# A hybrid conv, SSM and MoE layer on one core: earlier zero rows, later expert loads, finer waits, spread scans and column strips

## The edit

The zeros are written right after the load of the SSM's output, as whole rows of 2048 from a buffer at another place, and ScalarE waits for them ahead of its first copy of that output. Expert pieces 4 to 7 wait for the first gather. The first `w_out_a` piece waits for the conv pairs one by one, and the first GLU piece for two units of banks separately. The SSM parameters and scans are spread over more steps, with the outputs one step later. The SSM kernels and the router run with `tile_position`, four products into four strips of 32 PSUM partitions; the router's four partial sums are added by the product with `strips` that also transposes them.

```diff
-N_ZERO = 2 * (NOVER + 1)
+N_ZERO = NOVER + 1
...
-        zrow = at("zrow", [P, 1024], 176)
+        zrow = at("zrow", [P, D], 128)
...
-        lgT = at("lgT", [E, TT, P], 192)
-        wr = at("wr", [P, KD, E], 196)
+        lgT = at("lgT", [P, TT, P], 192)
+        wr = at("wr", [P, KD, 2 * E], 200.5)
...
             sp.wait_ge(s_x1t, 4 * TT)
             sp.wait_ge(s_x1o, X1_OUT)
+            sp.wait_ge(s_xg, 16)
             for i in range(RAW, 8):
                 load_expert(i, 0)
             sp.wait_ge(s_tab, 1)
-            sp.wait_ge(s_xg, 16)
...
             pool.dma_start(ys_lo[:].bitcast(F32), y_d.rearrange("(k p) j n -> p k (j n)", p=P)).then_inc(s_yl, 16)
+            lk.link(pool.memset(zrow[:], 0.0))
+            pool.dma_start(yb_d[0:E * P, :].rearrange("(b p) n -> p b n", p=P)[64:P],
+                           zrow[64:P, :].unsqueeze(1).to_broadcast([64, E, D])).then_inc(s_ybz, 16)
+            for b in range(E, NBLK):
+                pool.dma_start(yb_d[b * P:(b + 1) * P, :], zrow[:]).then_inc(s_ybz, 16)
...
-            pool.wait_ge(s_gm, 10)
-            lk.link(pool.memset(zrow[:], 0.0))
-            for c in range(2):
-                cols = slice(c * 1024, (c + 1) * 1024)
-                pool.dma_start(yb_d[0:E * P, cols].rearrange("(b p) n -> p b n", p=P)[64:P],
-                               zrow[64:P, :].unsqueeze(1).to_broadcast([64, E, 1024])).then_inc(s_ybz, 16)
-                for b in range(E, NBLK):
-                    pool.dma_start(yb_d[b * P:(b + 1) * P, cols], zrow[:]).then_inc(s_ybz, 16)
...
                 if q >= Q_CONV + 12 and q < Q_CONV + 20:
                     act.wait_ge(s_yl, 16)
+                    act.wait_ge(s_ybz, 16 * N_ZERO)
...
-                    act.wait_ge(s_ybz, 16 * N_ZERO)
...
-                for b in range(4):
-                    lk.go(dve.tensor_copy(kpd[:, 4 * b:4 * b + 4, 7:15, :],
-                                          ex[0:2 * H, b, :].rearrange("p (g d h) -> p g d h", g=4, h=H)))
+                by_four = kpd[:].rearrange("p (f a) d h -> p a f d h", a=4)
+                for a in range(4):
+                    lk.go(dve.tensor_copy(by_four[:, a, :, 7:15, :],
+                                          ex[2 * H * a:2 * H * (a + 1), 0, :]
+                                          .rearrange("p (f d h) -> p f d h", f=4, h=H)))
...
-                        w_steps(half, (0, 1, 2, 3))
+                        w_steps(half, (0, 1, 2, 3, 4))
                     if rel == 8:
-                        w_steps(half, (4, 5, 6))
+                        w_steps(half, (5, 6, 7))
                     if rel == 9:
-                        w_steps(half, (7,))
...
-                        scan_inside(half, (1, 2, 3, 4))
+                        scan_inside(half, (1, 2))
                     if rel == 10:
-                        scan_inside(half, (5, 6, 7))
-                        scan_over(half)
+                        scan_inside(half, (3, 4, 5))
                     if rel == 11:
                         pad_k(half)
-                        scan_back(half, (0, 1, 2))
+                        scan_inside(half, (6, 7))
                     if rel == 12:
-                        scan_back(half, (3, 4, 5))
+                        scan_over(half)
+                        scan_back(half, (0,))
+                    if rel == 13:
+                        scan_back(half, (1, 2, 3))
+                    if rel == 14:
+                        scan_back(half, (4, 5))
                         scan_back(half, (6,), s_st)
...
-                for g in range(HG):
+                for four in range(HG // 4):
                     for c in range(2):
-                        mm = pe.matmul(ex[0:2 * H, g // 4, (g % 4) * P:(g % 4 + 1) * P],
...
+                        for a in range(4):
+                            g = 4 * four + a
+                            mm = pe.matmul(ex[2 * H * a:2 * H * (a + 1), 0, four * P:(four + 1) * P],
+                                           lhsT=Bbd[:, c, g, :, :].rearrange("p r h -> p (r h)"),
+                                           rhs=W[:, c, g, 0:STEP, :].rearrange("p d h -> p (d h)"),
+                                           start=(c == 0), stop=(c == 1), tile_position=(0, 2 * H * a))
...
+            def conv_pair_ready(k):
+                if k % 2 == 0:
+                    pe.wait_ge(s_pal, k // 2 + 1)
...
-                    if q == Q_OA:
-                        pe.wait_ge(s_pal, 4)
-                    unit_piece(q, q % RAW, n % 2, (pa_hi, pa_lo), 0, True, True)
+                    unit_piece(q, q % RAW, n % 2, (pa_hi, pa_lo), 0, True, True,
+                               before=conv_pair_ready if q == Q_OA else None)
...
-                    if rel == 14:
+                    if rel == 15:
                         outputs(half)
...
                     if i == 0:
-                        pe.wait_ge(s_cp, 56)
+                        pe.wait_ge(s_cp, 54)
                     pe.wait_ge(s_gm, j + 1)
                     unit_piece(q, (2 * i) % RAW, 0, (ys_hi, ys_lo), 0, True, True, (dn, ex)[i])
+                    if i == 0:
+                        pe.wait_ge(s_cp, 56)
                     unit_piece(q + 1, (2 * i + 1) % RAW, 1, (ys_hi, ys_lo), 0, True, True, (dn, ex)[i])
...
-                    mm = pe.matmul(ex[0:E, 0, (t % 2) * P:(t % 2 + 1) * P], lhsT=wr[:, kk, :], rhs=x1T[:, t % 2, kk, :],
-                                   start=(first and k == 0), stop=(last and k == 3))
+                    mm = pe.matmul(ex[2 * E * k:2 * E * (k + 1), 0, (t % 2) * P:(t % 2 + 1) * P], lhsT=wr[:, kk, :],
+                                   rhs=x1T[:, t % 2, kk, :], start=first, stop=last, tile_position=(0, 2 * E * k))
...
-                pe.transpose(ex[:, 0, LGT + t * E:LGT + (t + 1) * E], lgT[:, t, :], ident[0:E, 0:E]).then_inc(s_lgx, 1)
+                pe.wait_ge(s_str, 1)
+                pe.matmul(ex[:, 0, LGT + t * E:LGT + (t + 1) * E], lhsT=lgT[:, t, :], rhs=strips[:],
+                          start=True, stop=True).then_inc(s_lgx, 1)
```

More of the change, by code:

```diff
@@ L210, in build_trunk @@
         gT1 = at("gT1", [P, 2 * KD], 197.8125)
-        brc = at("brc", [E, 1], 198)
+        brc = at("brc", [P, 1], 198)
         eio = at("eio", [P, 2, E], 198.125)
@@ L221, in build_trunk @@
         ovn = at("ovn", [P, NOVER + 1], 205.34375)
+        strips = at("strips", [P, E], 205.375)
         slots = at("slots", [P, P], 199, I32)
@@ L308, in build_trunk @@
         s_const2 = sem("router_constants_built")
+        s_str = sem("strip_sum_built")
         s_x = [sem(f"x_loaded{i}") for i in range(TT)]
@@ L653, in _ @@
             pool.dma_start(lnb1[:], ln1_b[0].partition_broadcast(P)).then_inc(s_lnp[1], 16)
-            pool.dma_start(wr[:], w_router.rearrange("(k p) e -> p k e", p=P)).then_inc(s_lnp[1], 16)
-            pool.dma_start(brc[:], b_router.rearrange("(e o) -> e o", o=1)).then_inc(s_lnp[1], 16)
+            lk.go(pool.memset(wr[:], 0.0))
+            lk.go(pool.memset(brc[:], 0.0))
+            lk.wait()
+            pool.dma_start(wr[:, :, 0:E], w_router.rearrange("(k p) e -> p k e", p=P)).then_inc(s_lnp[1], 16)
+            pool.dma_start(brc[0:E, :], b_router.rearrange("(e o) -> e o", o=1)).then_inc(s_lnp[1], 16)
             pool.dma_start(gb1n[0:KD, :], ln1_g[0].rearrange("(k p) -> k p", p=P)).then_inc(s_lnp[1], 16)
             pool.dma_start(gb1n[KD:2 * KD, :], ln1_b[0].rearrange("(k p) -> k p", p=P)).then_inc(s_lnp[1], 16)
-            pool.wait_ge(s_gm, 10)
-            lk.link(pool.memset(zrow[:], 0.0))
-            for c in range(2):
-                cols = slice(c * 1024, (c + 1) * 1024)
-                pool.dma_start(yb_d[0:E * P, cols].rearrange("(b p) n -> p b n", p=P)[64:P],
-                               zrow[64:P, :].unsqueeze(1).to_broadcast([64, E, 1024])).then_inc(s_ybz, 16)
-                for b in range(E, NBLK):
-                    pool.dma_start(yb_d[b * P:(b + 1) * P, cols], zrow[:]).then_inc(s_ybz, 16)
             pool.wait_ge(s_ml, 8)
@@ L965, in logits_out @@
                 act.wait_ge(s_log, t + 1)
-                act.activation(lgT[:, t, :], ex[0:E, 0, (t % 2) * P:(t % 2 + 1) * P], ACT.Identity,
+                act.activation(lgT[:, t, :], ex[:, 0, (t % 2) * P:(t % 2 + 1) * P], ACT.Identity,
                                bias=brc[:]).then_inc(s_lgt, 1)
@@ L1267, in parameters_3, with parameters_4 @@
                 link(ts(P8[:, :, 1, :], P8[:, :, 2, :], -1.0, None, ALU.mult))
+            def parameters_4():
                 co_re = v_(17).unsqueeze(2).to_broadcast([P, GG, H])
@@ L1409, in _ @@
                     parameters_3()
+                if q == 9:
+                    parameters_4()
                 if q >= Q_CONV + 12 and q < Q_CONV + 20:
@@ L1497, in x1_scale @@
                 tt(x1[:, t, :], x1[:, t, :], lng1[:], ALU.mult).then_inc(s_xm, 1)
+            link(tt(strips[:], ident[:, 0:E], ident[:, 2 * E:3 * E], ALU.add))
```

(14 more changed lines are left out.)

## The computation

```python
x = layer_norm(x, in_g, in_b)
h = x @ w_in                                  # 2048 x 8192
xin, c_gate, b_gate, u, g_a, g_b = split(h)
y_a = (b_gate * causal_conv3(c_gate * xin, conv_w)) @ w_out_a
ys = gelu(s5_mixer(u, ...))                   # 64 groups of 16 channels, 64 complex states
gv = ys @ w_glu
y_b = gv[..., :D_MODEL] * sigmoid(gv[..., D_MODEL:])
mixed = sigmoid(g_a) * y_a + sigmoid(g_b) * y_b
x = layer_norm(ALPHA * x + mixed @ w_o, ln1_g, ln1_b)
# MoE: 16 experts, the router picks 2 of them for a token; a block is up to 128 rows of one expert
ids, weights = route(x, w_router, b_router)
x = layer_norm(ALPHA * x + moe_ffn(x, ...), ln2_g, ln2_b)
```

## Baseline

| what | value |
|---|---|
| time, median of three | 2507.58 us |
| profiled execution, time / span | 2505.94 us / 2504.2 us |
| PE busy / DVE busy / ACT busy | 2347.5 / 1642.0 / 1244.6 us |
| chain of waits by engine | PE 85%, DVE 9%, DMA 4%, ACT 1%, issue 1% |
| PE waits for the first gather (`xg`) | 13.3 us |
| writes of zeros, 16 issues at 1084 to 1093 us | median to landing 46.7 us (4096 KB each) and 52.4 us (512 KB each), longest 72.3 us |
| loads of `w_in` between 540 and 700 us, 1024 KB each | median to landing 5.6 us |
| loads of `w_o` between 1060 and 1180 us, 1024 KB each | median to landing 18.7 us |

### One profiled run, no edit

How to read it: one execution, slowest core, us unless ns; L and a number is a source line. 1 busy time by engine, 2 the same in 40 slices (tenths; PEclk the granted TensorE clock), 3 DMA queues, 4 the chain that set the end, 5 groups by cost and what they waited for, 6 DMA issues and landing times.

```text
span 2504.2 us, 29236 instructions
## 1 busy us (share of the span) xinstructions
PE 2347.5 (94%) x11168; PEld 1945.9 (78%) x11168; DVE 1642.0 (66%) x1412; ACT 1244.6 (50%) x950; POOL 171.3 (7%) x219
## 2 busy tenths in 40 slices
PE   6999999999998999988988999999999999999970
PEld 5888888888887878876767888888888888888850
DVE  7757535713332225543567888888888888888858
ACT  4322122122221223322446787777777777787751
POOL 0000010000000011120002000000000000000015
PEclk9999999999999999999999999999999999999985
DMA  8552743653332445499449999999999999999954
GB/s 267 171 141 95 157 120 110 129 154 95 101 101 84 135 156 169 158 343 318 164 159 371 405 409 410 400 379 386 383 382 389 384 388 391 391 378 382 403 218 169
DMA packets 205722, 647.64 MB, mean 259 GB/s; under 512 B 25116, under 2 KB 115444, under 8 KB 149204
## 3 DMA queue, kind: packets, MB, share of 16 engines
q1 hardware_dynamic: 178628, 544.83, 58.8%
q0 software_dynamic: 17312, 76.65, 10.5%
q10 hardware_dynamic: 9712, 25.19, 2.8%
HBM read 590.31 MB, written 56.31 MB: 258 GB/s over the span
## 4 chain that ended last, share of the span: by engine, by line
PE 85%; DVE 9%; DMA 4%; ACT 1%; issue 1%; POOL 0%; ACTq 0%; POOLq 0%; SPq 0%; DVEq 0%
PE dn L120 11%; PE dn L122 11%; PE dn L121 11%; PE dn L1747 10%; PE dn L1748 10%; PE dn L1749 10%; PE ex L120 5%; PE ex L122 5%; PE ex L121 5%; DMA raw<-in_w_o 2%; DVE wlo L1109 2%; PE dn L2067 1%; PE ex L1749 1%; PE ex L1747 1%; PE ex L1748 1%
## 5 line engine op out<-in xcount | busy, mean ns | idle before, releaser
L1114 DVE TENSOR_TENSOR mlo<-raw,mhi 128x2048 fp32r<-128x2048 f32 x380 | 855.5, 2288 | 104.7 <-ACT mhi L792 104.3
L792 ACT ACTIVATE mhi<-raw 128x2048 fp32r<-128x2048 f32 x384 | 724.1, 1915 | 125.1 <-PE dn L122 91.1
L1109 DVE TENSOR_TENSOR wlo<-raw,whi 128x2048 fp32r<-128x2048 f32 x120 | 274.9, 2292 | 616.7 <-ACT whi L786 613.9
L786 ACT ACTIVATE whi<-raw 128x2048 fp32r<-128x2048 f32 x120 | 229.7, 1915 | 812.5 <-PE dn L1749 654.3
L1747 PE MATMUL dn<-xT_hi,whi 128*128 128x512 f32 x1024 | 401.6, 392 | 3.2 <-DVE wlo L1109 3.2
L120 PE MATMUL dn<-mhi,xg_hi 128*128 128x512 f32 x1024 | 400.2, 391 | 0.5 <-DVE xg_lo L1667 0.5
L1748 PE MATMUL dn<-xT_lo,whi 128*128 128x512 f32 x1024 | 399.0, 390 | 0.0
L1749 PE MATMUL dn<-xT_hi,wlo 128*128 128x512 f32 x1024 | 399.0, 390 | 0.0
L122 PE MATMUL dn<-mlo,xg_hi 128*128 128x512 f32 x1024 | 398.7, 389 | 0.0
L121 PE MATMUL dn<-mhi,xg_lo 128*128 128x512 f32 x1024 | 398.4, 389 | 0.0
L1747 PEld LDWEIGHTS dn<-xT_hi,whi 128*128 128x128 f32 x1024 | 192.5, 188 | 45.0 <-DVE wlo L1109 3.9
(11 more groups left out here) (363 smaller groups left out, 2459.7 us busy)
## 6 DMA issues: line engine op xcount, KB each, us to landing
raw<-in_w_gate SPq DMA_DIRECT2D x128, 1024.0 KB, 10.1
raw<-in_w_up SPq DMA_DIRECT2D x128, 1024.0 KB, 7.5
raw<-in_w_down SPq DMA_DIRECT2D x128, 1024.0 KB, 11.1
raw<-in_w_in SPq DMA_DIRECT2D x64, 1024.0 KB, 5.7
raw<-in_w_o SPq DMA_DIRECT2D x32, 1024.0 KB, 5.7
raw<-in_w_glu SPq DMA_DIRECT2D x16, 1024.0 KB, 5.4
sg_d<-sgst ACTq DMA_DIRECT2D x32, 256.0 KB, 2.8
raw<-in_w_out_a SPq DMA_DIRECT2D x8, 1024.0 KB, 5.6
```

What stands on the lines that cost most here:

```text
L786: act.activation(whi[:, s % RD, :], raw[:, s, :], ACT.Copy).then_inc(s_hi, 1)
L792: act.activation(mhi[:, i % RM, :], expert_raw(i % RAWM), ACT.Copy).then_inc(s_hi, 1)
L1109: tt(wlo[:, s % RD, :], raw[:, s, :], whi[:, s % RD, :].bitcast(F32), ALU.subtract).then_inc(s_lo, 1)
L1114: tt(mlo[:, i % RM, :], expert_raw(i % RAWM), mhi[:, i % RM, :].bitcast(F32), ALU.subtract)\
```

## Expected

TensorE was taken to bound the kernel nearly everywhere, through idle time, slow clock and its own work. Gains of 14 + 12 + 4 + 10 + 8 + 4 = 52 us, less 3 us, gave 2458 us, between 2444 and 2478.

## On the chip

The edit saved 1.8% of the run time.

The changed kernel takes 2462.44 us, the median of four runs (2461.59 to 2465.85), against 2508.02 us for the kernel before in the same session. The ratio is 0.9819, with a 95% interval of 0.9807 to 0.9831. The profiled span is 2460.3 us, 43.9 us less than before.

A forecast was written before the change was run, and what follows sets the result against it.

The forecast's parts named there:

- The strips: SSM kernels and router: four overlapping strips save about 10 us of 14.3 us TensorE time, and about 8 of 15.2 us.
- The spread of the scans: SSM stage: spreading the scans over more steps was taken as worth zero, TensorE hardly waiting there.
- The zeros: 1100 to 1180 us: moving the zeros returns about 14 of 16 us idle and slow clock; 3 us off for w_in loads.
- strongest way to the other side: Zeros in 8 KB runs starve conv pieces beside 1 KB w_in loads: 60 us loss, near 2515 us; slower had chance 0.03.
- The finer waits: 790 to 830 us: 7.9 us idle plus 5.2 us clock, about 12 us go; at the GLU's start about 4 us.
- The gather: First gather: 10.83 us beside four 1 MB loads becomes about 7, gaining 4 us; held pieces still arrive in time.
- The sum: Whole kernel: gains of 52 us, less 3 us for w_in loads beside the zeros, giving 2458 us.

## Afterwards

### Why the prediction was right, and which of its steps were not

The prediction said 2458 us; the kernel took 2462.44 us, faster by 45.6 us against 49.6 forecast. The main cause of the gain is time given back to TensorE in the trunk, from three parts: with the column strips undone alone the kernel took 2480.08 us (17.6 more), with the two fine waits undone alone 2479.27 us (16.8 more), and with the scans bunched again alone 2475.07 us (12.6 more). The zeros' move, undone alone, was worth 6.5 us (2468.95 us), and the hold of the expert pieces nothing (2462.64 us). These add to 53.7 us, more than the 45.6 us measured: the strips and the spread each need the other, so undoing either takes away a gain that both made.

**The strips, 10 us in the SSM kernels and 8 us in the router.** Right in sum, 17.6 us, but only together with the spread of the scans: with the strips in and the scans bunched the SSM stage was 2.3 us slower than in the kernel before. The hint was in the profile of before, where products with 64 output partitions cost 31 ns and those with 32 but twice the columns 112 ns. The SSM kernels fell from 14.3 to 3.9 us of busy time, 3.7 times. The Trainium skill, page "TensorE: Matmul & The Clock Gate", section "Part 3: Packing small matmuls — row/col tiling", gives 2.38 times for three such column tiles at 512 columns; no run here has three.

**The spread of the scans, zero.** This step failed. The prediction saw next to no waits for VectorE in that stage (1.7 us between 200 and 540 us) and called the spread free. Those waits were short because TensorE was as slow there as VectorE's chain of scans and split pieces. Once the strips took 5.2 us off TensorE in each half, VectorE was next: with the scans bunched TensorE waited 10.9 us for split pieces, and the strips gained nothing in that stage. Up to the SSM outputs the spread without strips gained 5.1 us on the kernel before and both together 16.3 us; over the whole kernel taking the spread out cost 12.6 us. So the spread was not worth zero even by itself, and most of its worth came with the strips.

**The zeros, 14 us in the w_o product less 3 us in the conv branch.** Both terms were mis-sized. The w_o product gave 18 to 20 us (its first to last product took 23.4 us less than before, of which 5.2 are router products, and 19.8 us more when the zeros alone were put back). The conv branch lost 11.8 us: a wait of 9.1 us and the slow products behind it. The prediction's own strongest way to the other side, zeros in 8 KB runs against w_in loads in 1 KB runs, did act, at a fifth of the 60 us that it named: a load took up to 54.9 us to land, but TensorE waited 9.1 us, as pieces already loaded covered the rest. With the zeros in 4 KB runs at the same place the wait vanished and the kernel took 2452.93 us. The queues then moved 3949 and 3952 packets in 60 us (and 1452 and 1455 in 40 us with 8 KB runs), so each had as many turns as the other, and the longer packet took the bytes.

**The finer waits, 12 us ahead of w_out_a and 4 us at the GLU's start.** Nearly right: 10.2 us up to the end of w_out_a and 5.6 us over the GLU. The first was 2 us too high because the clock was counted wrongly: a granted clock of 0.87 over 40 us was read as 5.2 us lost, but that mean includes time in which TensorE was idle anyway. The idle 7.9 us taken off the 10.2 us leave 2.3 us, and that is what the trace of before shows: products about 0.43 us apart in place of 0.23 us from 803.72 to 808.1 us.

**The gather, 4 us by holding four expert pieces, "the held pieces still arrive in time".** The first half was right: 10.83 us became 7.3 us. The second failed. Twelve pieces were then issued within 8.2 us, the last of them landed 32.90 us after its issue, and block 0 took 59.2 us from transposes to transposes against 54.5 us before. With the hold undone alone the time was the same, 2462.64 us.

**The sum.** The range of 2444 to 2478 us held the time, and the forecast came within 4.5 us of it, in part by luck, by errors that cancelled: the spread was worth up to 12.6 us and not zero, the zeros 6.5 us and not 11, the hold nothing and not 4 us.

### What to carry to other kernels

When one engine gets faster in a stage, ask which other engine stood just behind it: where the profile shows next to no waits, the other engine's order of work can still decide whether the gain arrives. Bulk writes moved to a quiet stretch still compete by packets, so give them runs no longer than they need beside loads with short runs, and count how long the buffers last. A load held back for the sake of a transfer on the critical path is owed again a few microseconds later; look at what it was ahead of.

### What the runs showed of the hardware that was not expected

- Two DMA queues with work shared the engines nearly packet for packet: 3949 packets of zeros (15.20 MB) beside 3952 of loads (4.00 MB) in 60 us with 4 KB zeros, 1452 (11.00 MB) beside 1455 (1.47 MB) in 40 us with 8 KB zeros.
- While the 8 KB zeros and 1 KB loads ran together, the engines moved some 230 GB/s, and over 400 GB/s once part of the zeros was done; with the DMA share at 1.0 in both, the share alone does not tell the rate. The step falls where one write lands. The rate of the changed kernel in slices of 1.5 us from 540 us, and its first write of zeros, issued at 533.2 us and so landed at 579.6 us:

```profile
GB/s 446 407 367 227 229 227 233 216 232 229 233 227 234 228 238 231 234 220 228 231 227 219 229 231 195 326 429 419 436 404 422 431 406 413 417 430 436 401 359 373
yb_d<-zrow POOLq DMA_DIRECT2D x1, 8192.0 KB, 46.4
```

That write is read from 64 partitions of `zrow` (64 to 127), the seven behind it from all 128. With 4 KB runs, where there are two such writes with seven others behind each, the rate falls to about 250 GB/s and rises to about 410 twice, each time where one of the two lands (560.4 and 592.2 us). No run changed only the partitions, so the cause is not shown.

- Four products in four strips of 32 output partitions showed the same duration each (273 to 274 ns) and 3.7 times less busy time together.
- After an idle gap of 8 to 9 us the products came about 0.43 us apart, at 1.2 GHz, before they were back at 0.23 us each; the price was 2.3 to 2.6 us a gap.
